# Issuing a linear's first weight unit in front of the preceding linear's last modulation slab

**Profile.** One profiled execution on the slowest core, in us unless ns is written; L12 is line 12 of the kernel. 1 busy time (PEld: TensorE's weight loads), 2 busy tenths in 40 slices (PEclk: granted clock), 3 DMA queues, 4 the chain that ended last, 5 costly groups with the idle time before them and its releaser, 6 DMA issues.

```text
span 4023.0 us, 51437 instructions
## 1 busy us (share of the span) xinstructions
PE 3846.3 (96%) x20234; PEld 3237.1 (80%) x20234; DVE 2541.1 (63%) x4095; ACT 1385.5 (34%) x1994; POOL 566.3 (14%) x559
## 2 busy tenths in 40 slices
PE   8999999999999999999998988989999989999998
PEld 6888877888888878778787678878888877888886
DVE  4666776754674667778346489676666367866335
ACT  2212334322232224432223169431221234853223
POOL 1000402300120012130004300150000141113001
PEclk7999999999999999999999999989999999999999
DMA  4554212334333422124322011213332112322221
GB/s 176 199 194 172 90 63 74 136 143 171 138 145 135 178 105 75 43 95 178 136 83 83 20 28 29 82 43 137 115 116 105 58 43 66 68 79 84 94 94 63
DMA packets 71229, 415.97 MB, mean 103 GB/s; under 512 B 8928, under 2 KB 12128, under 8 KB 30048
## 3 DMA queue, kind: packets, MB, share of 16 engines
q1 hardware_dynamic: 69744, 406.63, 28.6%
q10 hardware_dynamic: 1264, 6.29, 0.4%
HBM read 391.92 MB, written 2.10 MB: 98 GB/s over the span
## 4 chain that ended last, share of the span: by engine, by line
PE 78%; DVE 14%; issue 2%; ACT 2%; POOL 2%; DMA 1%; DVEq 0%; ACTq 0%; SPq 0%; POOLq 0%
PE ps L1927 24%; PE ps L1928 23%; PE ps L1929 23%; DVE nmax L3710 2%; PE ps L1921 1%; DVE w_lo L2744 1%; PE ps L2638 1%; POOL sq_h_lat L1049 1%; DVE gp_lo L3727 1%; DVE rstd_lat L3059 1%; DVE x_lat L3070 1%; DVE x_lat L3081 1%; DVE mp_lo L3727 1%; DVE gprob L3722 1%; PE ps L2167 1%
## 5 line engine op out<-in xcount | busy, mean ns | idle before, releaser
L1927 PE MATMUL ps<-h_hi,w_lo 128*128 128x512 f32 (+2 forms) x2872 | 1098.5, 382 | 74.7 <-DVE h_lo L3089 50.3
L1929 PE MATMUL ps<-h_hi,w_hi 128*128 128x512 f32 (+2 forms) x2872 | 1074.9, 374 | 0.0
L1928 PE MATMUL ps<-h_lo,w_hi 128*128 128x512 f32 (+1 forms) x2800 | 1048.4, 374 | 0.0
L2744 DVE TENSOR_TENSOR w_lo<-raw,w_hi 128x2048 fp32r<-128x2048 f32 (+3 forms) x262 | 562.6, 2148 | 600.4 <-ACT w_hi L1255 599.8
L1255 ACT ACTIVATE w_hi<-raw 128x2048 fp32r<-128x2048 f32 (+3 forms) x262 | 457.7, 1747 | 1368.5 <-PE ps L1929 1212.2
L1927 PEld LDWEIGHTS ps<-h_hi,w_lo 128*128 128x128 f32 (+1 forms) x2872 | 550.1, 192 | 183.9 <-DVE h_lo L3089 39.7
L1929 PEld LDWEIGHTS ps<-h_hi,w_hi 128*128 128x128 f32 (+1 forms) x2872 | 549.6, 191 | 96.1
L1928 PEld LDWEIGHTS ps<-h_lo,w_hi 128*128 128x128 f32 x2800 | 536.4, 192 | 87.3 <-issue 0.5
L1927 PE MATMUL ps<-hid_hi,w_lo 128*128 128x512 f32 (+1 forms) x1272 | 501.9, 395 | 13.8 <-DVE w_lo L2744 6.7
L2830 DVE SCALAR_TENSOR_TENSOR ada_acc<-raw,c_act,ada_acc 128x256 f32<-128x256 f32 x1141 | 500.0, 483 | 16.8
L1928 PE MATMUL ps<-hid_lo,w_hi 128*128 128x512 f32 (+1 forms) x1272 | 492.3, 387 | 0.0
(11 more groups left out here) (486 smaller groups left out, 5983.8 us busy)
## 6 DMA issues: line engine op xcount, KB each, us to landing
raw<-ada SPq DMA_DIRECT2D x114, 1024.0 KB, 4.8
raw<-ffn_in SPq DMA_DIRECT2D x87, 1024.0 KB, 6.7
raw<-mlp_in SPq DMA_DIRECT2D x32, 1024.0 KB, 4.8
raw<-mlp_out SPq DMA_DIRECT2D x32, 1024.0 KB, 5.1
raw<-ffn_out SPq DMA_DIRECT2D x32, 768.0 KB, 4.4
raw<-ffn_out SPq DMA_DIRECT2D x32, 640.0 KB, 3.9
raw<-mix_p SPq DMA_DIRECT2D x14, 1024.0 KB, 4.8
raw<-mix_x SPq DMA_DIRECT2D x8, 1024.0 KB, 4.9
```

What stands on the lines that cost most here:

```text
L1927: eng.matmul(out, lo_w, hi_x, start=first, stop=False, skip_group_check=True)
L1928: eng.matmul(out, hi_w, lo_x, start=False, stop=False, skip_group_check=True)
L1929: return eng.matmul(out, hi_w, hi_x, start=False, stop=last, skip_group_check=True)
L2744: eng.tensor_tensor(w_lo[:, slot, 0:ln.width], raw[:, slot, 0:ln.width], w_hi[:, slot, 0:ln.width].bitcast(F32), ALU.subtract).then_inc(s_ ...
```

**Timings so far.**

| what | before |
| --- | --- |
| time, median of 3 (range) | 4022.52 us (4018.44 to 4026.08) |
| profiled execution, its time / its span | 4024.75 us / 4023.0 us |
| mean granted TensorE clock | 0.975 of full speed |
| TensorE busy | 3846.3 us, 96% |
| VectorE busy | 2541.1 us, 63% |
| ScalarE busy | 1385.5 us, 34% |
| TensorE's own wait for `w_lo` (line 2744), whole span | 16.2 us in 7 waits |
| ScalarE's wait (line 1255) for `ffn_out` / `ffn_in` weights to land | 94.8 us in 9 / 53.8 us in 11 |
| TensorE busy in 200 to 212, in 860 to 875 and in 2860 to 2880 us, behind three other handovers | 12.00, 15.00 and 20.00 us |

**Reference program.**

```python
mod = (c_act @ ada_w[l] + ada_b[l]).reshape(b, N_SUB, 3, 1, D_MODEL)
h = modulate(x, mod[:, 0, 0], mod[:, 0, 1])          # x * (1 + scale) + shift
y = swiglu_ffn(h, ffn1_w_in[l], ffn1_w_out[l])       # (silu(h @ gate) * (h @ up)) @ w_out
x = layer_norm(ALPHA * x + 0.5 * mod[:, 0, 2] * y, ln_g[l, 0], ln_b[l, 0])
...                                                  # mixer, then a second ffn
# second block: the same shape, with modulation for latent and context tokens
mod_lat = (silu_c @ w_ada[i] + b_ada[i])[:, None, :]
mod_ctx = silu_cc @ w_ada[i] + b_ada[i]
```

**Patch.** Before the last slab of a linear that carries slabs, SyncE now loads unit 0 of the linear that comes next (stepping over one item that is no linear), behind the same wait as before; the next linear then leaves that load out.

```diff
-            for item in sched:
+            def load_unit(ln, i, pos):
+
+                slot = (ln.g0 + pos) % 2
+                eng.dma_start(raw[:, slot, 0:ln.width], t_in[ln.name][at(i)].rearrange("a p w -> p (a w)"))\
+                   .then_inc(s_raw[slot], 16)
+
+            begun = None
+            for j, item in enumerate(sched):
...
                     peel = min(ln.n, 2)
                     for i in range(peel if ln.g0 else 0):
+                        if i == 0 and begun is ln:
+                            continue
                         if ln.name == "mla_o" and i:
                             eng.wait_ge(t_y, mla.u0 + len(mla.units))
                         eng.wait_ge(s_wlo, ln.g0 + i - 1)
                         if ln.name != "mla_o" or i:
-                            load(i, i)
+                            load_unit(ln, i, i)
...
                     for lo, hi, seg in runs(ln, 1, peel, ln.n):
                         for it, u, i in steps(eng, lo, hi):
                             eng.wait_ge(s_wlo, i + (ln.g0 - 1))
-                            load(i, lo + u)
+                            load_unit(ln, i, lo + u)
                             ada(seg, i - 1, lo + u - 1)
+                    if ln.ada:
+                        begun = following_of(j) or sched[j + 2][1]
+                        eng.wait_ge(s_wlo, begun.g0 - 1)
+                        load_unit(begun, 0, 0)
                     for lo, hi, seg in runs(ln, 1, ln.n, ln.n + 1):
                         ada(seg, ln.n - 1, ln.n - 1)
```

More of the change, by code:

```diff
@@ L899, in _ @@
                     ln = item[1]
[L900 to L904, removed]
                     def ada(seg, i, pos):
```

**Estimate beforehand.** TensorE, busy for 96% of the span, was taken to bound the kernel. From 4022.5 us, 7.4 us of stops and 8.4 us of low clock came off, giving 4006.7, predicted as 4007 us, range 4000 to 4015.

**Outcome.** The edit hardly moved the run time (-0.39%).

| | before | after |
| --- | --- | --- |
| time, median of 14 (range) | 4019.82 us (4010.51 to 4026.08) | 4003.86 us (3996.80 to 4013.90) |
| ratio to before, 95% interval | | 0.9961, 0.9953 to 0.9969 |
| profiled execution, its time / its span | 4024.75 / 4023.0 us | 4004.30 / 4002.5 us |
| mean granted TensorE clock | 0.975 | 0.979 |
| TensorE busy | 3846.3 us | 3831.7 us |

The change made the kernel 0.39% faster, about 16 us. The forecast was 4007 us, against a time before of 4022.5 us.

A forecast was written before the change was run, and what follows sets the result against it.

The forecast's parts named there:

- The load starts 11.7 us sooner at the handover near 1911 us: SyncE queue: first weight unit's load starts at some 1899.3 instead of 1910.98; last slab and second unit keep their times.
- The strongest way to a slower kernel: Last slab lands behind the weight unit, new 2.5 us stops at half of some 14 handovers: 4048 us; slower 0.03.
- VectorE's split and slab pass come about 8 us earlier: VectorE splits the first unit about 8 us earlier, modulation slab earlier too; covers stops of 2.30, 2.67 and 2.45 us.
- TensorE stood in front of a result that queued behind the late split: At three handovers TensorE stands still 2.30, 2.67 and 2.45 us before a VectorE result queued behind that split.
- 7.4 us of standing still and 8.4 us of low clock: Gain at three handovers: 7.4 us from ended stops, 8.4 us from TensorE no longer running near its lower level afterwards.
- The term of 3.4 us that was carried over to the handover at 1445 us: Low-clock cost of 3.4 us, computed for 1933 to 1941 us, taken for the handover at 1445 too.
- The first of the clock terms, 1.6 us: Low clock behind the first stop: granted 0.59 in 278 to 282 us, costing 1.6 us.
- The other handovers give nothing: At the other handovers with slabs TensorE is busy throughout, so they give no gain.
- The guess that a part of the gain would meet the next wait: Part of the gain is lost to the next wait; called more likely than the slower kernel, no size given.

**Why the prediction was right.**

The main cause: the gain of 16 us (4019.82 to 4003.86 us, ratio 0.9961, 0.9953 to 0.9969) comes from three stops of TensorE, of 2.30, 2.67 and 2.45 us, that the earlier load ends, and from the low clock behind them (granted 0.50 to 0.75 over 4 to 8 us). TensorE stood there for work that queued on VectorE and ScalarE behind the rounding and splitting of a weight unit that was loaded late. With the new order of the loads at those three handovers alone the kernel took 4008.6 us against 4022.5 (ratio 0.9969, 0.9958 to 0.9981), with it at all others 4024.5 (0.9998, 0.9988 to 1.0009).

- *The load starts 11.7 us sooner at the handover near 1911 us, and the last slab and the second unit keep their times.* So it was in the main: once the 12 us won earlier are taken off, the load went out 11.7 us sooner, the last slab where it was and the second unit 0.7 us earlier. At the handover near 1425 us it was 11.7 us too, at the one near 266 us 8.8 us. The strongest way to a slower kernel, slabs that land late, did not happen: neither before nor after does VectorE's view of waits have one for a landing.
- *VectorE's split and slab pass come about 8 us earlier, and that covers each stop.* The split came 7.7 us earlier near 1911 us; at the first handover it was less, 6.3 us (from 274.57 to 266.33 us, less the 1.9 us by which the trace was ahead), and that was enough for a stop of 2.30 us. In the trace after, TensorE is busy throughout at all three.
- *TensorE stood in front of a result that queued behind the late split.* That was argued from the order of the rows, and then shown: with the loads left in their old order, but at these three handovers the evacuation (and VectorE's slab pass) put ahead of the late rounding and split, the kernel took 4007.5 us (ratio 0.9966, 0.9953 to 0.9979), as good as the change within the intervals. The prediction named only VectorE. ScalarE did the same: its `gate_t` stood in program order behind a rounding that had waited 13.95 us for the weights. The page "PSUM — Partial Sum Buffer" of the Trainium skill says under "Engine vs sequencer instructions" that the queues of ScalarE and VectorE are strictly first in, first out; the trace agrees, since that evacuation started at 1918.98 us, as the rounding of 1.49 us from 1917.59 us ended, and with the order turned it started when TensorE had finished its tile, 7.6 us ahead of that rounding.
- *7.4 us of standing still and 8.4 us of low clock, 15.8 in all.* The steps between the two traces are 4.05, 5.92 and 5.87 us, 15.8 in all, and the medians differ by 16.0. The term of 3.4 us that was carried over to the handover at 1445 us was 0.4 too large for the stretch of 8 us it stood for: there the clock was granted at 0.50 over 4 us and 0.75 over 4 us, 3.0 us; low clock in the part of a microsecond ahead of the stretches used, at 1445 and at 278 us, made up for it. That the sum met the medians so closely is in part luck, since the clock terms came from a single trace: in the trace of the run that left these three handovers alone, the low clock behind the same stops cost 1.7, nothing and 1.7 us. The split into the two parts was tested with 33 extra matmuls in place of the stops: they can win back only the clock, and the kernel took 4014.5 us, 8.0 us less (4.0 to 12.1), with the granted clock at 1.00 behind each. So the size of the clock's share, 8.4 us in the forecast, is borne out within that interval. The first of the clock terms, 1.6 us, showed only 0.4 there, as two short stops of 0.17 and 0.96 us took the rest.
- *The other handovers give nothing.* The run with the new order at those alone bears it out: it took 73.6 us of waiting from ScalarE and no time from the kernel that can be seen (at most 5 us by its interval).
- The guess that a part of the gain would meet the next wait was not borne out: across each of the four other handovers with slabs between 302 and 1389 us the lead stayed within 0.1 us, and at 1955 us all three steps stood in full.

The predicted 4007 us lies 3 us above the measured 4003.9, and that is the base: it was taken as 4022.5 from three runs, and 14 runs gave 4019.8.

What stays open: the run at the three handovers alone gave 12.5 us by its ratio, the full change 15.7; the intervals overlap widely, and a small rest elsewhere can be neither shown nor excluded. The trace of the run at the three handovers alone has the same three steps to 0.1 us and lost 3.4 us between 2207 and 2707 us, where no linear with slabs ends, so what sets it apart from the full change is not at the three handovers; that it is not at the others either is likely, but not shown. The two profiled spans differ by another 4.7 us outside the three steps; the 2.3 us of it near 3363 and 3585 us go with a different granted clock in the two traces, and what makes the clock fall in one execution and not in another is not shown.

**What to carry to other kernels.**

Ask of a late load not how long an engine waited for it, but what stands behind that wait in the same engine's program order: here 73.6 us of an idle ScalarE were worth nothing, while splits that came late by 6 to 8 us stopped TensorE three times through the evacuations and slab passes queued behind it. Such a stop can be ended from either side, by an earlier load or by putting the work that is ready ahead of the work that waits; the two gave the same here. And price a short stop of TensorE with the low clock behind it: in the trace of the kernel before, 2.5 us of standing still cost 5.9 us. That price is an average at best, as the next section shows.

**What the runs showed of the hardware.**

A stop of 2.3 to 2.7 us was enough for the granted clock of TensorE to fall to 0.50, the 1.2 GHz level, after it had been busy at 1.00 without a break (for 24, 42 and 30 us ahead of the three). In the kernel before, behind the stop of 2.67 us:

```profile
1446.00:1450.00 4.00, 4.00 (x15) 0.50 0.19 77
1450.00:1454.00 4.00, 4.00 (x15) 0.75 0.00 0
```

But not each time. In the run with the new order everywhere but at these three handovers, the same place had a stop of 2.57 us, and behind it:

```profile
1450.00:1454.00 4.00, 4.00 (x23) 1.00 0.13 55
1454.00:1458.00 4.00, 4.00 (x19) 1.00 0.00 0
```

The same stop thus cost some 3 us more in one execution than in another; there the trace gained 3.1 us on that of before without any change at this place. Some of the 15 us by which executions of the kernel before differ may be of this kind; that was not measured. Shorter stops behave alike: behind stops of 1.10, 0.90 and 1.73 us in a row the granted clock was 1.00 in the trace of before near 460 us and 0.57 over 4 us in the trace after the change at the same place, with 1.2 us lost. A sum that takes the low clock from one trace is right on average only if its spells happen to be typical; here the 8.4 us from one trace lie near the 8.0 us (4.0 to 12.1) of the run in which extra matmuls filled the three stops. The Trainium skill's "TensorE: Matmul & The Clock Gate" says under "What's actually happening" that the gate's default is the low state, that activity releases it, and that the number of slow matmuls at a kernel's start varies from run to run of the same kernel; the 0.50 of one trace and the 1.00 of the other show such a variation in the middle of a kernel.
